# Moving first loads, small transfers and the sums of squares in a two-block transformer kernel

## The diff under test

It does several things. (1) The first 16 modulation tiles are loaded by six transfers in place of 16, and x is loaded behind the first four tiles instead of behind eight. (2) On ScalarE and VectorE the softplus of the RG-LRU parameter goes behind the squares of x and behind the first eight modulation tiles; the root goes ahead of the scaling of x. (3) Four modulation tiles leave lru_gates and ffn_up0 (two each), four leave q, and eight go to ffn_down0. (4) The write of the bias rows to HBM (8 x 128 x 384 float32) is cut into eight transfers issued by SyncE in ffn_up0, the table read back from it is loaded in ffn_down0, and so are the constants, meta and heads. (5) In the residual phases ScalarE casts a weight chunk ahead of `raw_high` for all eight tiles, VectorE makes `raw_low` ahead of the residual add, one tile of each moves to a later place, and the squares are added up as they come. (6) TensorE's sum over partitions moves from the fifth to the third step of the first group. (7) The second sum of squares of the last residual phase of block 1 is added up on GpSimd.

```diff
--- before.py
+++ after.py
@@ -38,7 +38,7 @@
 MOD_FIRST = 2 * DT8
 MOD_RING = 4
 
-FIRST_MODS = tuple(range(DT8, 2 * DT8)) + tuple(range(DT8))
+FIRST_MODS = ((8, 4), (12, 4), (0, 4), (4, 2), (6, 1), (7, 1))
 
 PARAMS = [("norm_mix", 16), ("norm_ffn", 16), ("kv_norm", 8), ("final_norm", 8),
           ("lru_conv_w", 40), ("lru_conv_b", 10), ("lru_b_gates", 20), ("lru_lambda", 10),
@@ -109,7 +109,7 @@
 
 SHIFT = {"mix0": 0, "ffn0": 24, "kv": 48, "mix1": 64, "ffn1": 88}
 
-RAW_AT = {4: (0, 1), 5: (2, 3), 6: (4, 5), 7: (6,)}
+RAW_AT = {4: (0, 1), 5: (2, 3), 6: (4,), 7: (5, 6)}
 SIGNALS = {"conv_split": ("mixed",), "conv_silu": ("mixed", "high"), "vtok": ("turned", "copied"),
            "glu": ("high", "low"), "conv_gate": ("high", "low"), "merge_split": ("mixed", "high", "low"),
            "rotate": ("mixed",)}
@@ -120,14 +120,14 @@
     seq = dict(off=META, T=SEQ)
     mix = dict(raw=10, raw_of="mix0", raw_rhs="HX", plain=True, **seq)
     ph = [Phase("lru_x", "conv_split", 10, mods=10, **mix),
-          Phase("lru_gates", "gates", 10, "XC", (4,), mods=10, plain=True, **seq),
+          Phase("lru_gates", "gates", 10, "XC", (4,), mods=8, plain=True, **seq),
           Phase("lru_y", "act", 10, mods=6, **mix),
           Phase("lru_out", "resid", 8, "XC", (5, 5), norm="ffn0", mods=10, plain=True, **seq),
-          Phase("ffn_up0", "glu", 44, lead=4, mods=36, quiet=8, raw=4, raw_of="ffn0", raw_rhs="RA", **seq),
-          Phase("ffn_down0", "resid", 8, "F", (8, 8, 6), norm="kv", mods=12, **seq),
+          Phase("ffn_up0", "glu", 44, lead=4, mods=34, quiet=8, raw=4, raw_of="ffn0", raw_rhs="RA", **seq),
+          Phase("ffn_down0", "resid", 8, "F", (8, 8, 6), norm="kv", mods=20, **seq),
           Phase("kv_k", "act", 4, lead=4, raw=4, raw_of="kv", raw_rhs="H", **seq),
           Phase("kv_v", "vtok", 4, raw=4, raw_of="kv", raw_rhs="H", **seq),
-          Phase("q", "act", 8, "Y", mods=4, **seq),
+          Phase("q", "act", 8, "Y", **seq),
           Phase("attn_out", "resid", 8, norm="ffn1", lead=4, **seq),
           Phase("ffn_up1", "glu", 44, lead=4, mods=8, raw=4, raw_of="ffn1", raw_rhs="RA", **seq),
           Phase("ffn_down1", "resid", 8, "F", (8, 8, 6), norm="pre0", **seq)]
@@ -322,11 +322,11 @@
         const_ready, silu_c = sem("const_ready"), sem("silu_c")
 
 
-        mod_first = [sem(f"mod_first{i}") for i in range(MOD_FIRST)]
+        mod_first = [sem(f"mod_first{i}") for i in range(len(FIRST_MODS))]
         mod_ready = [sem(f"mod_ready{i}") for i in range(MOD_RING)]
         mod_done = sem("mod_done")
 
-        squares_added, squares2 = sem("squares_added"), sem("squares2")
+        squares_added, squares2, squares2_added = sem("squares_added"), sem("squares2"), sem("squares2_added")
         scale_ready, raw_hi, raw_lo, root1_ready = sem("scale_ready"), sem("raw_hi"), sem("raw_lo"), sem("root1_ready")
         squares, sum_done, rstd_ready = sem("squares"), sem("sum_done"), sem("rstd_ready")
         scaled, h_hi, h_lo, x_new = sem("scaled"), sem("h_hi_ready"), sem("h_lo_ready"), sem("x_new")
@@ -400,8 +400,9 @@
                 sp.wait_ge(mod_done, max(MOD_FIRST, m - MOD_RING + 1))
                 sp.dma_start(MW[:, b, :], a["mod_w"][m]).then_inc(mod_ready[b], 16)
 
-            def load_first(m):
-                sp.dma_start(MW8[:, m, :], a["mod_w"][m]).then_inc(mod_first[m], 16)
+            def load_first(q):
+                m, n = FIRST_MODS[q]
+                sp.dma_start(MW8[:, m:m + n, :], a["mod_w"][m:m + n].rearrange("u p n -> p u n")).then_inc(mod_first[q], 16)
 
             def load(p, x):
                 if x.gen:
@@ -413,13 +414,12 @@
             sp.dma_start(CBC[:, :], a["c"].to_broadcast([P, D])).then_inc(loaded["c"], 16)
             sp.dma_start(PV[:, :], a["params"]).then_inc(loaded["params"], 16)
             sp.dma_start(MOD[:, :], a["mod_b"]).then_inc(loaded["mod_b"], 16)
-            for m in FIRST_MODS[:DT8]:
-                load_first(m)
+            load_first(0)
             sp.dma_start(X[:, :, META:], a["x"]).then_inc(loaded["x"], 16)
-            for m in FIRST_MODS[DT8:]:
-                load_first(m)
             sp.dma_start(OH[:, :], a["onehot"]).then_inc(loaded["onehot"], 16)
             sp.dma_start(RB[:, :], a["rel_bias"]).then_inc(loaded["onehot"], 16)
+            for q in range(1, len(FIRST_MODS)):
+                load_first(q)
 
             mods_of = [m for p in ph for m in p.mod_tiles]
             for p, x in chunks_all:
@@ -437,12 +437,23 @@
                 if p.name.startswith("r_q") and x is p.seq[7]:
                     sp.wait_ge(side["cb_done"], 4 * (p.l + 1))
                     sp.dma_start(AB[:, :, :], acs_rows[p.l][8:16].unsqueeze(0).to_broadcast([P, 8, TOK])).then_inc(side["acs_high"], 16)
-                if p.name == "ffn_up0" and x is p.seq[2]:
-
-                    sp.wait_ge(side["bias_out"], 16)
+                if p.name == "ffn_up0" and x.t in range(12, 28, 2):
+
+                    h = (x.t - 12) // 2
+                    sp.wait_ge(side["bias_row"], 1)
+                    sp.dma_start(bias_rows[h:h + 1], BR[h:h + 1, :].unsqueeze(1).to_broadcast([1, P, BIASW]))\
+                        .then_inc(side["bias_out"], 16)
+                if p.name == "ffn_down0" and x is p.seq[0]:
+
+                    sp.wait_ge(side["bias_out"], 16 * 8)
                     sp.dma_start(CS[:, :], a["consts"]).then_inc(loaded["consts"], 16)
                     sp.dma_start(X[:, :, 0:META], a["meta"]).then_inc(loaded["meta"], 16)
                     sp.dma_start(SM[0:16, EAL:EAL + 4], a["heads"]).then_inc(loaded["heads"], 16)
+                if p.name == "ffn_down0" and x is p.seq[8]:
+
+                    sp.wait_ge(side["lru_y32"], LT)
+                    sp.dma_start(BT[:, :, :], bass.AP(tensor=bias_rows.tensor, offset=P - 1,
+                                                      ap=[[BIASW - 1, P], [P * BIASW, 8], [1, SEQ]])).then_inc(loaded["bias"], 16)
             for k in range(DT8):
                 sp.wait_ge(x_new, 8 * x_no["fpost1"] + k + 1)
                 sp.dma_start(out[:, k, :], X[:, k, META:]).then_inc(stored, 16)
@@ -464,6 +475,9 @@
                         ins.then_inc(done, 1)
 
             for p in ph:
+                if p.name == "ffn_down1":
+                    pool.wait_ge(squares2, 1)
+                    add_up(squares2, 1, M, SUM2, 0, TOK, squares2_added)
                 if p.name.startswith("mix_out"):
                     add_up(squares, 8 * stat_no[f"fpre{p.l}"], S8, SUM1, p.off, p.T, squares_added)
                 if p.name == "ffn_down2":
@@ -774,7 +788,7 @@
                         first = i == 0 and p.raw and p.kind != "vtok" and not p.plain
                         early = first and p.raw_of in scale_no
                         if early:
-                            inside = {4: lambda: sum_up(p.raw_of, p.T if p.raw_of in SHIFT else SEQ)}
+                            inside = {2: lambda: sum_up(p.raw_of, p.T if p.raw_of in SHIFT else SEQ)}
                         group(p, xs, ready, seen, inside if i == 0 else None)
                         if first and not early:
                             sum_up(p.raw_of, p.T)
@@ -986,8 +1000,7 @@
                     act.activation(dst, LA[:, t, :], ACT.Tanh, scale=SM[:, SPT + t:SPT + t + 1]).then_inc(side["gate_tanh"], 1)
                     return
                 if p.kind == "resid":
-                    if t < DT8 - 2:
-                        cut()
+                    cut()
                     for k in RAW_AT.get(t, ()):
                         raw_high(p.norm, k, META, SEQ)
                     act.wait_ge(bank_free[s], free)
@@ -997,9 +1010,6 @@
                     if p.norm == "pre0":
                         act.activation(M[:, t, META:], X[:, t, META:], ACT.Square,
                                        scale=col(PV, PCOL["final_norm"] + t)).then_inc(squares2, 1)
-                    if t == DT8 - 1:
-                        make_high(x.g - 1 + HI_AHEAD)
-                        cut()
                     return
                 cut()
 
@@ -1242,28 +1252,20 @@
             table("silu_and_others")
             act.wait_ge(loaded["c"], 16)
             act.activation(CBC[:, :], CBC[:, :], ACT.Silu).then_inc(silu_c, 1)
-            act.wait_ge(const_ready, 2)
-            softplus(SM[:, SPT:SPT + LT], SM[:, SPW:SPW + 10], SM[:, SPW + 20:SPW + 30], SM[:, SPW + 10:SPW + 20], 1)
             act.wait_ge(loaded["x"], 16)
             for k in range(DT8):
                 act.activation(S8[:, k, META:], X[:, k, META:], ACT.Square).then_inc(squares, 1)
+            act.wait_ge(const_ready, 2)
+            softplus(SM[:, SPT:SPT + LT], SM[:, SPW:SPW + 10], SM[:, SPW + 20:SPW + 30], SM[:, SPW + 10:SPW + 20], 1)
+            root("mix0", SEQ)
             act.wait_ge(side["x_scale"], 1)
             for k in range(DT8):
                 act.activation(HX[:, k, META:], X[:, k, META:], ACT.Identity, scale=col(SM, GS + k)).then_inc(side["x_in"], 1)
```

(45 more changed lines are left out.)

## The computation

```python
# block 1, modulated from c: layer 0 mixes by an RG-LRU, layer 1 by attention
cs = silu(c)
mod = cs @ mod_w[l] + mod_b[l]          # six sections of 1024 for each layer; kv_mod adds two
h = rmsnorm(x, norm_mix[l]) * (1 + sc_m) + sh_m
x = x + g_m * mixer(h)                  # lru_out, attn_out
h = rmsnorm(x, norm_ffn[l]) * (1 + sc_f) + sh_f
x = x + g_f * swiglu(h)                 # ffn_up0/ffn_down0, ffn_up1/ffn_down1
kv = shared_kv(x, ...)                  # between the layers: kv_k, kv_v
# attention adds a bias that depends on the distance, from rel_bias and a one-hot table
x = rmsnorm(x, final_norm)
# block 2: meta (16 tokens) is put ahead of x; two hybrid layers of four mixers, then a SwiGLU each
```

## Where the time went without the edit

| what | value |
|---|---|
| median of 3 runs | 2347.57 us (2347.04 to 2350.47) |
| the profiled execution, its own time | 2347.57 us |
| its span | 2345.0 us |
| TensorE matmul busy | 2223.7 us, 95% |
| VectorE busy | 1568.9 us, 67% |
| ScalarE busy | 1172.0 us, 50% |
| GpSimd busy | 17.9 us, 1% |
| read from HBM | 422.87 MB |

### Profiler output for the unedited kernel

The page is one execution under the profiler, slowest core; times in us unless marked ns, Lnnn a source line. Parts: engine busy times, 40 slices in busy tenths (PEclk is TensorE's granted clock), DMA queues, the critical chain, the costliest instruction groups (busy, mean ns, idle before and its releaser), DMA issues.

```text
span 2345.0 us, 40932 instructions
## 1 busy us (share of the span) xinstructions
PE 2223.7 (95%) x17110; PEld 2174.7 (93%) x17110; DVE 1568.9 (67%) x2571; ACT 1172.0 (50%) x1930; POOL 17.9 (1%) x25
## 2 busy tenths in 40 slices
PE   6989998899999998999999899999998999998998
PEld 4779998899999998899999899999988999998998
DVE  6778976776568677665555765586867746566763
ACT  2535445554444665445454644544755454555543
POOL 0000000000000000000000100000000000000000
PEclk9999999999999999999999999999999999999999
DMA  9988984356655553444434455555643535344663
GB/s 336 345 279 302 369 298 167 139 180 224 188 169 173 194 174 107 139 148 136 152 116 137 164 178 163 153 180 181 195 140 108 177 111 180 117 148 153 186 180 117
DMA packets 123182, 428.19 MB, mean 183 GB/s; under 512 B 14520, under 2 KB 18808, under 8 KB 122360
## 3 DMA queue, kind: packets, MB, share of 16 engines
q1 hardware_dynamic: 120928, 422.96, 54.9%
q10 hardware_dynamic: 2072, 2.62, 0.5%
HBM read 422.87 MB, written 2.66 MB: 181 GB/s over the span
## 4 chain that ended last, share of the span: by engine, by line
PE 81%; DVE 10%; ACT 4%; DMA 3%; issue 1%; SPq 1%; DVEq 0%; ACTq 0%
PE stream L477 25%; PE stream L479 25%; PE stream L478 25%; DVE w_lo L391 2%; PE side L616 2%; DMA mod_raw<-in_mod_w 2%; PE side L609 1%; PE stream L483 1%; DVE mod_raw L1335 1%; ACT L1029 1%; ACT w_hi L848 1%; DMA mod_raw_first<-in_mod_w 1%; DVE scratch L1731 1%; SPq L404 1%; PE side L550 0%
## 5 line engine op out<-in xcount | busy, mean ns | idle before, releaser
L477 PE MATMUL stream<-h_hi,w_hi 128*128 128x272 f32 (+2 forms) x3408 | 990.2, 291 | 18.5 <-DVE h_lo L1506 6.7
L479 PE MATMUL stream<-h_hi,w_lo 128*128 128x272 f32 (+2 forms) x3408 | 978.3, 287 | 0.0
L478 PE MATMUL stream<-h_lo,w_hi 128*128 128x272 f32 (+2 forms) x3408 | 976.3, 286 | 0.0
L391 DVE TENSOR_TENSOR w_lo<-raw,w_hi 128x1024 fp32r<-128x1024 f32 (+1 forms) x650 | 780.6, 1206 | 171.7 <-ACT w_hi L848 170.1
L848 ACT CAST w_hi<-raw 128x1024 fp32r<-128x1024 f32 (+1 forms) x650 | 662.1, 1035 | 242.1 <-DMA raw<-in_ffn_down 88.1
L477 PEld LDWEIGHTS stream<-h_hi,w_hi 128*128 128x128 f32 x3408 | 646.9, 190 | 24.1 <-issue 17.2
L479 PEld LDWEIGHTS stream<-h_hi,w_lo 128*128 128x128 f32 x3408 | 646.6, 190 | 0.0
L478 PEld LDWEIGHTS stream<-h_lo,w_hi 128*128 128x128 f32 x3408 | 645.9, 190 | 0.7
L477 PE MATMUL stream<-f_hi,w_hi 128*128 128x256 f32 (+1 forms) x704 | 198.9, 283 | 0.0
L479 PE MATMUL stream<-f_hi,w_lo 128*128 128x256 f32 (+1 forms) x704 | 198.6, 282 | 0.0
L478 PE MATMUL stream<-f_lo,w_hi 128*128 128x256 f32 (+1 forms) x704 | 198.1, 281 | 0.0
(11 more groups left out here) (323 smaller groups left out, 2907.2 us busy)
## 6 DMA issues: line engine op xcount, KB each, us to landing
raw<-in_ffn_up SPq DMA_DIRECT2D x176, 512.0 KB, 3.6
mod_raw<-in_mod_w SPq DMA_DIRECT2D x96, 512.0 KB, 4.6
raw<-in_ffn_down SPq DMA_DIRECT2D x64, 512.0 KB, 3.7
raw<-in_a_cx SPq DMA_DIRECT2D x32, 512.0 KB, 4.2
raw<-in_up_a SPq DMA_DIRECT2D x32, 512.0 KB, 3.6
raw<-in_up_b SPq DMA_DIRECT2D x32, 512.0 KB, 3.5
raw<-in_up_c SPq DMA_DIRECT2D x32, 512.0 KB, 3.5
raw<-in_b_kq SPq DMA_DIRECT2D x32, 512.0 KB, 3.5
```

The source lines that it names most:

```text
L391: eng.tensor_tensor(w_lo[:, x.slot, 0:x.kb * P], raw[:, x.slot, 0:x.kb * P], w_hi[:, x.slot, 0:x.kb * P].bitcast(F32), ALU.subtract).then_ ...
L477: pe.matmul(ps, w_hi[:, x.slot, W], rhs[0][:, k, off:off + n], start=first, stop=False)
L478: pe.matmul(ps, w_hi[:, x.slot, W], rhs[1][:, k, off:off + n], start=False, stop=False)
L479: return pe.matmul(ps, w_lo[:, x.slot, W], rhs[0][:, k, off:off + n], start=False, stop=last)
```

## Expected

TensorE sets the end, so a change counts only where it waits or runs slowly. Terms: -2 -8 +5 -4 -1.5 = -10.5 us, giving 2337 us, range 2324 to 2351 us; faster 0.68, same 0.16, slower 0.16.

## Timing with the edit

New time over old: 1.0074, so slower.

The changed kernel takes 2364.68 us (2362.01 to 2369.19, 4 runs) against 2347.31 us (2346.62 to 2350.47, 4 runs) on the same chip: ratio 1.0074, 95% interval 1.0053 to 1.0093. It is slower by 17.4 us. The profiled span is 2362.4 us.

The account below looks back on a forecast made before the run.

Parts of the forecast that it names:

- the border term: Four places where TensorE waits 17.8 us for the residual: earlier sums and fewer VectorE adds may give -4 us over them.
- the moved transfers and the tiles: 192 to 345 us: 7.5 MB more, about 21 us of transfer, mostly absorbed by spare share and prefetch; booked +5 us.
- The term for the border to ffn_up0: Border to ffn_up0, where TensorE waits 7.52 us and the clock is then 0.90: loads moved away give -8 us.
- The start: Stream starts some 5 us later; less DMA traffic at 68 to 102 us is worth 7 us; net -2 us.
- Fewer tiles beside q: Beside q: four modulation tiles less give -1.5 us.
- The tiles in ffn_down0: 192 to 345 us: six more tiles counted within the 7.5 MB that come in, booked together at +5 us.
- The prediction's way to a slower kernel: Added traffic starves TensorE through ffn_down0 by 15 us, later start not won back: 2357 us; slower overall 0.16.

## Looking back

### Why the prediction was wrong

The forecast was 10.5 us less, 2337 us; the kernel took 17.4 us more. This has two causes: the new order in the residual phases (with it put back alone the kernel took 2350.89 us, 13.8 us less than 2364.68) and the moved small transfers, the write of the bias rows above all (2353.87 us with all of them put back, 10.8 us less; 2356.73 us with the write alone, 8.0 us less). These runs were timed on another chip; set against the kernel before on each chip, the gains are 12.4, 9.4 and 6.6 us. With order and transfers both put back it took 2344.85 us, against 2347.07 us for the kernel before. The prediction gave the first the wrong sign and mis-sized the second.

**The first cause is the new order in the four residual phases.** The prediction booked -4 us for the borders, from earlier sums and less VectorE work, and named only in passing that a cast put ahead of raw_high can hold the last residual up. Put alone into the kernel before, this order made it slower by 10.2 us (2357.26 against 2347.07 us, ratio 1.0045). For the last four tiles VectorE now makes the low parts of earlier tiles ahead of the residual add, and needs ScalarE's high parts for them; ScalarE makes these behind a 0.94 us cast and behind the square of the tile before, which needs the residual add before it. So the two engines take turns: the last two steps from add to add take 2.78 and 3.17 us, with VectorE idle for 0.43 us in each, where before they took 2.32 and 2.72 us without idle time. From the fourth add to the eighth it is 12.91 us in place of 10.66 ahead of ffn_up1, and the next phase can't start before the last residual add frees its bank. The four stretches grew by 3.0, 3.2, 2.8 and 2.4 us. The step that failed is the border term: it counted VectorE's work and did not follow the chain from one residual add to the next.

**The second is the write of the bias rows, moved into a stretch without spare DMA time.** The prediction counted the moved transfers and the tiles by bytes, let spare share and prefetch take most, and booked +5 us. The stretch from ffn_up0 to kv_k became 23.0 us longer. With the write alone put back ahead of lru_x it lost 16.4 of them, with all small transfers put back 20.2. The write isn't expensive by its 1.6 MB: as one transfer at the same place it took the rate from 351 to 93 GB/s for 28 us, and TensorE idled 15.22 us. In eight transfers it left 284 and 301 GB/s in the two windows from 190 to 250 us, where the kernel before had 336 and 368: without the writes' own bytes that is 5.1 MB less of weights and tiles, by our estimate 15 us of transfer at 350 GB/s, near the 16.4 us. Neither one transfer in place of eight (2367.73 us) nor ScalarE's queue in place of SyncE's (2364.32 us) helped. The kernel before pays for the same dip at a cheaper place: from 44 to 60 us it moves 186 GB/s at a share of 0.68 while TensorE is busy in all of these 16 us, and only behind it, from 68 to 102 us, is TensorE busy for 29.26 of 34 us, where the changed kernel has 34.00:

```profile
68.00:102.00 34.00, 34.00 (x159) 29.82 (x158) 27.00 (x63) 25.27 (x53) 0.00 (x0) 1.00 0.91 338
```

The lines of the kernel before that show the dip (timeline of the DMA queue, where one issue is 0.33 us when nothing holds it up, then windows):

```profile
46.87 4.05 SPq L401 DMA_DIRECT2D mod_raw<-in_mod_w  x1
50.96 4.62 SPq L410 DMA_DIRECT2D raw<-in_lru_gates  x1
```

```profile
44.00:60.00 16.00, 16.00 (x75) 13.98 (x74) 13.59 (x33) 5.55 (x10) 0.00 (x0) 1.00 0.68 186
```

**The term for the border to ffn_up0 was too large.** The prediction took 8 us for the loads moved away from there. The changed kernel waits 5.71 us in place of 7.52 there, 1.8 us less. The loads' own price is 3.6 us: with the write put back ffn_up0 starts at 172.15 us, with the write and the loads at 175.77 us, and the wait is 6.25 or 9.99 us. The new residual order took part of it back: with the order alone put back the wait there is 3.97 us.

**The start was forecast well.** It was to put the stream off by some 5 us, from 4 us of idle VectorE between the grouped tiles and 2 us of softplus, and still win 2 us by the end of the RG-LRU. VectorE idles 3.37 us between the groups and spends 2.2 us on the softplus; the stream starts at 35.84 in place of 30.56 us. The last product of lru_out ends at 160.3 us (166.03 - 5.71) in place of 162.3 (169.86 - 7.52). The forecast counted the write that left this stretch by its bytes, some 4 us; put back, it costs 6.1 us up to ffn_up0.

**Fewer tiles beside q** were to give 1.5 us. The stretch from kv_k to ffn_up1 is 2.8 us shorter, although the new order costs 2.8 us in it, and with the tiles put back it is 3.5 us longer again: this term was too small.

**The tiles in ffn_down0** are a smaller part: put back alone, with those beside the other phases, they gave 7.0 us. But with write, loads and order put back and the tiles left there, the kernel took 2344.85 us, no slower than before (ratio 0.9991, 0.9982 to 1.0000), and the stretch from ffn_up0 to kv_k was only 1.3 us longer than before. They cost mainly on top of a backlog. The prediction's way to a slower kernel, that the added traffic starves TensorE by 15 us and the later start is not won back, came true in its first half alone, and by the write more than by the traffic's bytes.

The Trainium skill, "DMA: Bandwidth & Descriptors", section "Rules for kernel authors", says that an outermost dimension under 16 confines a transfer to as many DMA engines at most. By that rule the single write (8 outermost) runs on eight of the 16 and each of the eight writes (128 outermost) on all; the traces agree as far as they go: the share is 0.58 around the single write and 0.95 to 0.97 around the eight. Its section "Issuing engines are not separate DMA queues" says that transfers from different engines' queues end up on the same 16 DMA engines, and the run with ScalarE's queue agrees: 173 GB/s over the 28 us behind the write.

What stays open: why this write slows the others so much. It reads 128 times the same 1.5 KB of one partition for each head, and no run here tried another source or a write of other form. The moving of the constants and that of the bias table were not measured apart from each other. Nor were the pieces of the new order (cast, low parts, sums): that the round trip is the cost, and not the two sums more between the adds, is read from the trace, where VectorE stands idle behind each sum. The sum over partitions at the third step and the sum on GpSimd were not run apart either; with the first loads, the tiles and the sums left as changed, the kernel was about 2 us faster than before.

### What to carry to other kernels

Before putting an operation ahead of the one that frees a bank, follow what it waits for on the other engine: two engines that were a few instructions apart can be made to take turns, and the round trip then comes once for each tile. A transfer's price is not its bytes: look at the rate and at the time of the neighbouring issues around it where it stands today, and move it only to a stretch with DMA time to spare. When a change bundles parts, price each by itself, since gains at one place (ffn_up0 9.7 us earlier by the moved transfers) hide behind larger losses further on (20.2 us in the stretch behind it).

### What the runs showed of the hardware

A write of 1.6 MB to HBM whose rows are repeats of eight partitions' 1.5 KB drops what the DMA engines move from 351 to 93 GB/s for 28 us, at a share of 0.58, and issues of other transfers on SyncE's queue mostly take 4 to 5 us in place of 0.33. From ScalarE's queue the same write left 173 GB/s over 28 us, and SyncE's issues stretched too. The share alone doesn't show it when the write is cut in eight: 0.95 to 0.97 at 284 to 301 GB/s, against 0.93 to 0.99 at 336 to 368 GB/s in the same windows before.
